# The four-tile block of the MLP takes its third and fourth quarter together in the middle of the order

### Which function is being tuned?

```
def post_block(x, mix, w_out, ln1_w, ln1_b, w_up, w_down, ln2_w, ln2_b):
    x = layer_norm(ALPHA * x + jnp.einsum('btm,md->btd', mix, w_out), ln1_w, ln1_b)
    h = jnp.square(jax.nn.relu(jnp.einsum('btd,df->btf', x, w_up)))
    return layer_norm(ALPHA * x + jnp.einsum('btf,fd->btd', h, w_down), ln2_w, ln2_b)
```

### Which lines change?

The order of units from number 13 on was (group, block) (2,3), (3,0), (3,1), (3,2), (3,3), (2,4), (3,4); it becomes (2,3), (3,3), (3,0), (3,1), (3,2), (2,4), (3,4). Block 3 no longer has a down-projection of its third quarter alone: units 13 and 14 share one, accumulated in PSUM over 16 matmuls for each half tile, as units 18 and 19 of block 4 had already. TensorE's order there is up 13, down 12, up 14, down 14, up 15, up 16, down 15, up 17, down 16, and so on. The norm's work on ScalarE and GpSimd is assigned to units by two tables, `DONE_AFTER` (a unit's tiles but its last two) and `LATE_IN` (its last two).

```diff
--- before.py
+++ after.py
@@ -122,23 +122,30 @@
 NU = 20
 
 
-GB = [(v // 5, v % 5) for v in range(14)] + [(3, 0), (3, 1), (3, 2), (3, 3), (2, 4), (3, 4)]
-BEFORE = [None] * 5 + [v - 5 for v in range(5, 14)] + [10, 11, 12, 13, None, 9]
+GB = [(v // 5, v % 5) for v in range(13)] + [(2, 3), (3, 3), (3, 0), (3, 1), (3, 2), (2, 4), (3, 4)]
+FIRST_OF_GRP = (0, 5, 10, 14)
+MERGED = (14, 19)
+BEFORE = [None] * 5 + [v - 5 for v in range(5, 13)] + [None, 8, 10, 11, 12, None, 9]
+DONE_AFTER = {14: 14, 16: 15, 17: 16, 18: 17}
+LATE_IN = {15: 14, 17: 15, 18: 16, 19: 17}
 
 
 def parts(u):
 
     b = GB[u][1]
-    return [] if u == NU - 2 else BLK[b] + ([NTP] if b == 0 else [])
+    return [] if u + 1 in MERGED else BLK[b] + ([NTP] if b == 0 else [])
 
 
 DN0 = [0]
 for _u in range(NU):
     DN0.append(DN0[-1] + 2 * len(parts(_u)))
 UNIT_SEQ = [("down", 0)]
-for _u in range(2, NU - 1):
+for _u in range(2, 14):
     UNIT_SEQ += [("up", _u), ("down", _u - 1)]
-UNIT_SEQ += [("up", NU - 1), ("down", NU - 1)]
+UNIT_SEQ += [("up", 14), ("down", 14), ("up", 15)]
+for _u in range(16, 19):
+    UNIT_SEQ += [("up", _u), ("down", _u - 1)]
+UNIT_SEQ += [("up", 19), ("down", 19)]
 
 
 LOAD_AT = {3: (1, 0), 4: (1, 4), 6: (2, 0), 7: (2, 3), 8: (2, 6), 11: (3, 0), 12: (3, 4)}
@@ -790,7 +797,7 @@
                     if n >= 2:
                         pe.wait_ge(a_hr, n - 1)
                     for kc in range(8):
-                        if b == 0 and fc % 2 == 0 and kc == 0:
+                        if u in FIRST_OF_GRP and fc % 2 == 0 and kc == 0:
                             pe.wait_ge(d_wup[bi][fc // 2], use)
                         ins = pe.matmul(PB[up_bank(fc)][:, 0:ncol], lhsT=wup(bi, fc // 2)[:, kc, fc % 2 * 128:fc % 2 * 128 + 128],
                                         rhs=x1T[b][:, kc, :], start=(kc == 0), stop=(kc == 7))
@@ -808,8 +815,7 @@
 
             def mlp_down(u):
                 grp, b = GB[u]
-                use = 16 * (grp // 2 + 1)
-                halves_of_ff = (u - 1, u) if u == NU - 1 else (u,)
+                halves_of_ff = (u - 1, u) if u in MERGED else (u,)
                 for ti, t in enumerate(parts(u)):
                     if t == NTP:
                         sample_down(u, DN0[u] + 2 * ti)
@@ -823,8 +829,8 @@
                             for fc in range(8):
                                 if ti == 0 and hf == 0:
                                     pe.wait_ge(g_hT, 8 * v + fc + 1)
-                                    if b == 0 and fc % 2 == 0:
-                                        pe.wait_ge(d_wdn[bi][fc // 2], use)
+                                    if v in FIRST_OF_GRP and fc % 2 == 0:
+                                        pe.wait_ge(d_wdn[bi][fc // 2], 16 * (GB[v][0] // 2 + 1))
                                 ins = pe.matmul(PB[dn_bank(n)][:, :], lhsT=hT[v % 2][:, fc, ti * 128:(ti + 1) * 128],
                                                 rhs=wdn(bi, fc)[:, hf * 512:(hf + 1) * 512], start=(fc == 0 and v == halves_of_ff[0]),
                                                 stop=(fc == 7 and v == u))
@@ -888,8 +894,9 @@
 
             def late_tiles(u):
 
-                n = len(parts(u - 2))
-                return [(u - 2, n - 2), (u - 2, n - 1)]
+                v = LATE_IN[u]
+                n = len(parts(v))
+                return [(v, n - 2), (v, n - 1)]
 
             def sq_copy(s):
                 R = rows_of(tile_of(s))
@@ -1141,7 +1148,7 @@
                         x1_cast(BLK[3][0])
                         ln_normalise(NS - 1)
                         x1_cast(BLK[3][1])
-                    if u >= 16:
+                    if u in LATE_IN:
                         if fc in (1, 4):
                             y_deviation(*late_tiles(u)[fc // 4])
                         if fc in (2, 6):
@@ -1150,9 +1157,9 @@
                     act.wait_ge(g_yeps, 1)
                     act.wait_ge(d_ln2, 32)
                     ln2_to_psum(lnb_b, (0, 1), a_lnb)
-                if 15 <= u < NU - 1:
-                    for ti in range(len(parts(u - 1)) - 2):
-                        y_both(u - 1, ti)
+                if u in DONE_AFTER:
+                    for ti in range(len(parts(DONE_AFTER[u])) - 2):
+                        y_both(DONE_AFTER[u], ti)
             act.wait_ge(a_hr, 8 * NU)
             ln2_to_psum(lnw_b, (2, 3), a_lnw)
             y_both(NU - 1, 0)
@@ -1805,7 +1812,7 @@
                 n, ncol = 8 * u + fc, BCOL[GB[u][1]]
                 pool.wait_ge(a_hr, n + 1)
                 if fc == 0 and u >= 2:
-                    pool.wait_ge(p_dn, DN0[u - 1])
+                    pool.wait_ge(p_dn, DN0[u] if u - 1 in MERGED else DN0[u - 1])
                 TT(hT[u % 2][:, fc, 0:ncol], hr[n % 2][:, 0:ncol], hr[n % 2][:, 0:ncol], op=ALU.mult).then_inc(g_hT, 1)
 
             def y_weight(k):
@@ -1864,11 +1871,15 @@
                     for n in (NS - 2, NS - 1):
                         ln_weight(n)
                         ln_bias(n)
-                if 15 <= u < NU - 1:
-                    for k in range(first_k(u - 1) - (2 if u > 15 else 0), first_k(u) - 2):
+                if u in LATE_IN and u < NU - 1:
+                    end = first_k(LATE_IN[u] + 1)
+                    for k in (end - 2, end - 1):
                         y_weight(k)
-            y_weight(NT - 5)
-            y_weight(NT - 4)
+                if u in DONE_AFTER:
+                    for k in range(first_k(DONE_AFTER[u]), first_k(DONE_AFTER[u] + 1) - 2):
+                        y_weight(k)
+            for k in (NT - 5, NT - 4):
+                y_weight(k)
             y_weight(NT - 3)
             y_bias(NT - 3, slice(0, 512))
             y_weight(NT - 2)
```

### What did one profiled run look like?

One profiled execution on the slowest core, in us unless ns is written; L12 is line 12 of the kernel. 1 busy time (PEld: TensorE's weight loads), 2 busy tenths in 40 slices (PEclk: granted clock), 3 DMA queues, 4 the chain that ended last, 5 costly groups with the idle time before them and its releaser, 6 DMA issues.

```text
span 770.9 us, 14408 instructions; the slowest of 8 cores (762.9 to 770.9 us)
## 1 busy us (share of the span) xinstructions
PE 721.1 (94%) x4294; PEld 364.2 (47%) x4360; DVE 382.6 (50%) x940; ACT 275.9 (36%) x612; POOL 438.5 (57%) x551
## 2 busy tenths in 40 slices
PE   2589989999999998999989999999999999999996
PEld 0234545455455554544445554455554455444452
DVE  0256978889888987252202232111132212765756
ACT  1253646566656644342221111122211212533331
POOL 6144578878887897857442333433433233566664
PEclk9898999999999999999999999999999999999998
DMA  9997994789876795732991156300385000112213
GB/s 157 182 249 150 203 164 119 155 160 188 152 171 157 139 144 119 111 69 42 117 155 30 15 69 82 55 1 1 37 98 85 1 1 1 56 34 83 82 57 137
DMA packets 115676, 77.64 MB, mean 101 GB/s; under 512 B 80784, under 2 KB 100816, under 8 KB 115600
## 3 DMA queue, kind: packets, MB, share of 16 engines
q0 software_dynamic: 25488, 26.48, 24.1%
q1 hardware_dynamic: 83920, 33.47, 21.5%
q10 hardware_dynamic: 6192, 16.76, 7.8%
HBM read 71.57 MB, written 9.47 MB: 105 GB/s over the span
## 4 chain that ended last, share of the span: by engine, by line
PE 81%; DMA 6%; DVE 4%; issue 3%; SPq 3%; ACT 2%; DVEq 0%; POOL 0%; ACTq 0%; POOLq 0%
PE pb L795 28%; PE pb L828 26%; PE pb L459 16%; PE pb L687 6%; DMA WA<-w_in 2%; DMA x1T<-x1bf 2%; SPq L1934 1%; SPq L1906 1%; DMA qkT<-qk_tm 1%; DMA PTall<-Pall 1%; PE pb L609 1%; PE pb L648 1%; SPq L1908 1%; DVE pb L1218 1%; DVE yacc L1430 1%
## 5 line engine op out<-in xcount | busy, mean ns | idle before, releaser
L1809 POOL TENSOR_TENSOR hT<-hr 128x384 bf16<-128x384 bf16 (+2 forms) x160 | 140.8, 883 | 212.0 <-ACT hr L1053 211.1
L795 PE MATMUL pb<-x1T,WA 128*128 128x384 bf16 (+2 forms) x1114 | 202.6, 341 | 4.3 <-DMA x1T<-x1bf 2.6
L1053 ACT ACTIVATE hr<-pb 128x384 bf16<-128x384 f32 (+2 forms) x160 | 82.5, 517 | 284.1 <-PE pb L795 279.7
L459 PE MATMUL pb<-WA,xT 128*128 128x512 bf16 (+1 forms) x736 | 166.4, 369 | 3.7 <-issue 2.3
L1430 DVE TENSOR_TENSOR yacc<-yacc,pb 128x512 f32<-128x512 f32 x90 | 61.7, 686 | 192.8 <-PE pb L828 192.8
L795 PEld LDWEIGHTS pb<-x1T,WA 128*128 128x128 bf16 x1120 | 109.2, 98 | 95.4 <-issue 9.6
L828 PE MATMUL pb<-WB,hT 128*128 128x512 bf16 x501 | 111.2, 379 | 0.6
L828 PE MATMUL pb<-WA,hT 128*128 128x512 bf16 x499 | 111.1, 379 | 0.7
L459 PEld LDWEIGHTS pb<-WA,xT 128*128 128x128 bf16 x768 | 71.9, 99 | 74.9 <-issue 12.1
L828 PEld LDWEIGHTS pb<-WA,hT 128*128 128x128 bf16 x512 | 50.1, 98 | 59.8
L828 PEld LDWEIGHTS pb<-WB,hT 128*128 128x128 bf16 x512 | 50.1, 98 | 59.7
(11 more groups left out here) (165 smaller groups left out, 779.8 us busy)
## 6 DMA issues: line engine op xcount, KB each, us to landing
yacc<-xp ACTq DMA_DIRECT2D x16, 512.0 KB, 5.6
y_p<-yacc SPq DMA_DIRECT2D x15, 512.0 KB, 2.6
WA<-w_up POOLq DMA_DIRECT2D x14, 512.0 KB, 9.0
yacc<-xpt ACTq DMA_DIRECT2D x13, 512.0 KB, 4.1
WA<-w_in POOLq DMA_DIRECT2D x4, 1024.0 KB, 33.0
WA<-w_down POOLq DMA_DIRECT2D x8, 512.0 KB, 6.9
WB<-w_down POOLq DMA_DIRECT2D x8, 512.0 KB, 8.9
yacc<-w_out POOLq DMA_DIRECT2D x2, 1024.0 KB, 46.9
```

Of the source, the lines that this page charges most:

```text
L459: ins = pe.matmul(PB[bank_of(s, name)][0:R, 0:c1 - c0], lhsT=x_of(s)[:, kc, 0:R], rhs=w_in_sb(name)[:, kc, :], start=(kc == 0), stop=(kc = ...
L795: ins = pe.matmul(PB[up_bank(fc)][:, 0:ncol], lhsT=wup(bi, fc // 2)[:, kc, fc % 2 * 128:fc % 2 * 128 + 128], rhs=x1T[b][:, kc, :], start=( ...
L1053: act.activation(hr[n % 2][:, 0:ncol], PB[up_bank(fc)][:, 0:ncol], AF.Relu).then_inc(a_hr, 1)
L1809: TT(hT[u % 2][:, fc, 0:ncol], hr[n % 2][:, 0:ncol], hr[n % 2][:, 0:ncol], op=ALU.mult).then_inc(g_hT, 1)
```

### How fast was the old version?

| | before |
|---|---|
| time, median of 3 runs | 769.63 us (768.28 to 770.58) |
| the profiled execution's own time | 772.5 us |
| its span on the slowest core | 770.9 us |
| spans of the 8 cores | 762.9 to 770.9 us |
| TensorE busy (matmul) | 721.1 us, 94% |
| GpSimd busy | 438.5 us, 57% |
| VectorE busy | 382.6 us, 50% |
| ScalarE busy | 275.9 us, 36% |
| chain that ended last: TensorE's share | 81% |

### What did the forecast say?

The prediction took TensorE to bound the kernel where the change acts, with hardly any waits to gain from. Its sum was 769.6 + 2.8 - 0 = 772.4 us, 0.36% slower, range 769.3 to 775.0 us.

### What happened to the run time?

The kernel now needs 0.61% more time.

| | before | after |
|---|---|---|
| time, median of 13 runs each | 770.85 us | 775.55 us |
| ratio, 95% interval | | 1.0061 (1.0041 to 1.0081) |
| the profiled execution's own time | 772.5 us | 775.45 us |
| its span on the slowest core | 770.9 us | 773.9 us |
| spans of the 8 cores | 762.9 to 770.9 us | 765.9 to 773.9 us |

The changed kernel is slower by 0.61%, which is 4.7 us. The median of before over the 13 runs shared with the changed kernel is 770.85 us, and not the 769.63 us of its first three. In a few executions of either kernel the cores of a die show a lower granted clock (0.81 to 0.87 in those of 878.65 and 908.13 us with the changed kernel); medians in this document are over all executions, ratios and intervals leave these out. The interval allows a loss of 3.2 to 6.2 us (0.0041 and 0.0081 of 770.85 us).

A forecast was written before the change was run, and what follows sets the result against it.

The forecast's parts named there:

- a new wait of 2.8 us: Unit 16's up-projection: TensorE stands once for 2.5 to 3 us, entered in the sum as 2.8 us.
- the cost of the wait: TensorE behind the wait in unit 16: a square (0.83 us) is shorter than a slice, so nothing more is lost.
- chain of squares, `hr` buffers and relus: Unit 16: GpSimd's pair delays the first square to 7.15 us, the third relu to 7.7 us; TensorE's fifth slice waits.
- the base: Time of the kernel before, from which the sum started: 769.6 us.
- The eight adds taken from VectorE: Eight adds of half tiles, 0.686 us each, about 5.5 us, are off the path and gain nothing.
- The down-projection directly behind its up-projection: Units 13 and 14, merged: costs nothing, as eight matmuls on unit 13's squares cover unit 14's last square.
- The 1.1 us of short waits beside the sample rows: TensorE's short waits move one place along with the sample rows' block and stay.
- The end: The tail behind the last matmul keeps its order.
- The strongest way to no loss: The 1.1 us of waits goes and the new stand is only 1.5 us, giving 770.0 us.

### Why was the prediction wrong?

The prediction said 772.4 us, from 769.6 us and a new wait of 2.8 us, with a range up to 775.0 us; the kernel took 775.55 us against 770.85 us. The direction was right, and so were the place and nearly the length of the wait; its price was too small.

**The main cause.** The new order puts the up-projections of units 15 and 16 one behind the other, and GpSimd has two multiplies by the norm's weight (4.65 us) between their squares. In the old order such a pair ran while TensorE was in a down-projection. Now the squares of unit 16 come late, ScalarE's third relu finds no free `hr` buffer, and TensorE has to wait for that relu. TensorE stands for 2.9 us in unit 16 on every core, and in 11 of 16 cores of two profiles its clock falls for some microseconds, from late in that wait or soon after it, and costs 1.4 to 1.7 us more. With the two multiplies moved behind the squares of unit 16 and all else of the change kept, the ratio to the kernel before was 1.0009 (0.9986 to 1.0031), and the stretch from unit 14 to the last up-projection took 138.7 to 138.8 us on all cores, as before, where the changed kernel takes 141.8 to 143.5 us.

**The step that failed: the cost of the wait.** The prediction said that TensorE stands for 2.5 to 3 us, once, and that afterwards nothing more is lost. The wait was 2.88 us. But the prediction took the cost of a wait to be its length, and put the clock behind it at nothing. On core 2 the 16 matmuls behind the wait took 4.28 us instead of 2.76 us, at a granted clock of 0.66 over 5 us and of 0.50, which is 1.2 GHz, over 2 us within them. Instead of 2.8 us the new term was therefore 3.1 us on a core that kept its clock and 4.5 to 4.8 us on one that didn't, measured over the stretch from unit 14 to the last up-projection. In both profiles of the changed kernel the slowest core, which sets the time, was of the second kind. The 4.7 us between the medians fit that, but do not prove the size: their interval is 3.2 to 6.2 us.

That the standstill is what does it, and not GpSimd, was shown by leaving the multiplies out of the way and letting ScalarE make five copies of no use in the same place. TensorE then stood for 2.97 us, the clock fell on five of eight cores, which took 1.3 us or more longer than the other three, and the ratio was 1.0050 (1.0032 to 1.0068). With a standstill of 0.6 us (one of the two multiplies left between the two up-projections) and of 1.1 us (three copies on ScalarE) no core showed a lower clock there. Nothing between 1.1 and 2.9 us was tried.

The Trainium skill, TensorE: Matmul & The Clock Gate, Part 1: The HAM clock gate, says that the default state is the throttled one and that activity releases the throttle. The traces agree: the clock was 1.00 ahead of the standstill, fell only with the long ones, and was back at 1.00 from 673 to 678 us on core 2, while TensorE worked. The same section says that the number of slow matmuls at a kernel's start varies from run to run of the same kernel. No run here shows that for the start. What varied here, behind a standstill in the middle, was whether the clock fell at all: the same 2.9 us of wait left 5 of 16 cores at full clock.

**The length of the wait, in part luck.** The prediction's chain of squares, `hr` buffers and relus has the right links. Its own steps let the third relu end 7.7 us after unit 16's first matmul, where TensorE could have gone on after 5.2 us. That is 2.5 us; the 2.8 us of the sum come from no row. It took the last square of unit 15 to start 0.76 us after unit 16's first matmul. That figure is of a unit of the old order in which ScalarE had no norm to scale. Here ScalarE had a scaling of 1.23 us ahead of the last relu, and the square started 1.25 us after it. These 0.5 us are about what brings 2.5 to 2.88 us.

**A smaller part: the base.** The sum began at 769.6 us, the median of three runs; over 13 runs the kernel before took 770.85 us. This 1.2 us is in the miss of the absolute time. The other 1.9 us are the difference between 4.7 and 2.8 us. Either alone would have left the time inside the range: 769.6 + 4.7 = 774.3 us, and 770.85 + 2.8 = 773.7 us.

**What held.** The eight adds taken from VectorE (61.7 to 56.3 us busy) moved nothing, as said. The down-projection directly behind its up-projection cost nothing: the last square of unit 14 ended at 628.81 us on core 1, in time for its matmul, the last of eight that began at 628.44 us. The 1.1 us of short waits beside the sample rows moved along with them from unit 16 to unit 17 and stayed (4.0 us in all is 1.1 and 2.9). The end, from ScalarE's copy of the norm's weight behind the last relu to the start of the last matmul, was the same, 19.4 us. The strongest way to no loss, that those 1.1 us vanish and the new wait is 1.5 us, did not come about in either half.

### What carries over to other kernels?

When an order of work is changed, look not only at what moves but at what no longer stands between two things: here a down-projection fell out from between two up-projections, and the in-order queue of an idle-looking engine (57% busy) kept its 4.7 us in the gap. Moving two multiplies behind the squares of the next unit gave the loss back. Count a standstill of the bounding matmul engine at little more than its length only while it is short (0.6 and 1.1 us cost 0.8 and 1.3 us here); at 2.9 us it cost 3.1 us on some cores and 4.5 to 4.8 us on most, and with eight cores the time goes by the slowest. To see an effect of a few tenths of a per cent, measure between two marks inside the kernel, here two copies of ScalarE at either end of the stretch that was changed: in the kernel before, the spans of the cores of one execution differ by 8 us, the stretch between the marks by less than 0.1 us. When a chain of short steps is read from another unit, look what else its engines do there: a scaling of 1.23 us on ScalarE made the chain start 0.5 us late.

### What did the runs show of the hardware?

A wait of 2.88 to 2.97 us in a stretch of dense matmuls brought a stretch at the lower clock in 16 of 24 cores (5 of 8 and 6 of 8 with GpSimd's pair, 5 of 8 with ScalarE's copies), while the other 8, with the same wait in the same place, kept 1.00. With waits of 0.58 us and 1.08 us in the same place it stayed at 1.00 in all 16 cores. The fall did not always come after the wait: on core 1 of the changed kernel it came 0.6 us before TensorE resumed, on core 2 1.1 us after. A core whose clock fell took 1.3 to 1.8 us longer, over the stretch from unit 14 to the last up-projection, than those of the same execution that kept it; one core of the run with five copies took 2.8 us longer (144.7 against 141.9 us). What tells the one kind of core from the other was not tried. The copy of 1024 columns from f32 to bf16 took 1.04 us on ScalarE where its scaling of 1024 columns in f32 takes 1.24 us.
